# Down projection of a feed-forward network as seven block products in place of eight

### Which function is being tuned?

```python
x = x + (g_a * y_a + g_b * y_b) @ w_o
h = rms_norm(x, norm2_g)
f_gate, f_val = jnp.split(h @ w_up, 2, axis=-1)      # (rows, 2816) each
f_gate, new_f = causal_dwconv(f_gate, st_f, dw_f)    # three taps, per channel
x = x + (silu(f_gate) * f_val) @ w_down              # (rows, 2816) @ (2816, 1024)
y = rms_norm(x, final_g)
```

### What was edited?

For all groups but the last, the down projection is computed by a scheme with seven products of half blocks. The 256 inner channels (k-tiles 1 and 2), the 1024 output channels (two halves of 512) and the 1088 columns (two halves of 544) make 2 x 2 blocks A (weights) and B (values). Eight sums of blocks are formed first, S1 to S4 of weights and T1 to T4 of values; seven products of one weight block with one value block follow, each of 4 output blocks x 2 column halves of 272 x 3 hi/lo matmuls. A product of one output block goes to the upper 272 columns of two banks; four such pairs of banks form a ring over `X`, `Y` and `S`, and VectorE adds each product, 544 columns, to one of seven running targets: four blocks of the residual (C11, C12, C21, C22) and three extra sums (sum1, sum6, sum7). The sums are run through all ten groups and are joined into the residual once, in the last group; before the first group one block of the residual is subtracted from another so that the joins come out right. The last group keeps the plain form.

With it go these: the high and low parts of the sums and blocks are made by ScalarE and VectorE in new places; the low part of an up weight is written over the raw weight (`wf_lo`), so the next load into that slot waits for the unit that uses it (`load_up`); the down weights of a group are loaded after the previous down projection; the taps stand behind the adds and not between them; GpSimd clears the three sums; buffers are laid out anew.

```diff
+    HN, MH, MW = (W - P0) // 2, KD // 2, KD // 2 * P
+    M1, M2, M3, M4, M5, M6, M7 = range(7)
+    DOWN = [(m, j) for m in range(MH) for j in (M5, M1, M6, M2, M7, M3, M4)]
+    ND = len(DOWN)
+    RING = [CHUNKS + 1, 2 * CHUNKS, CHUNKS - 1, 0]
+    R0 = 512 - HN // 2
...
+        JOIN_AFTER = [(0, 2), (0, 5)]
...
-            with sp.Fori(0, G) as i:
...
+            def load_up(c, n0, i=0, in_place=True):
+                s = n0 % 2
+                if in_place:
+                    sp.wait_ge(unit_done, n0 - 1 + 4 * i)
+                else:
+                    sp.wait_ge(wlo_done, n0 - 1)
+                sp.dma_start(w_raw[:, s, :].rearrange("p (k c) -> p k c", k=KD),
+                             w_up_cols[:, :, bass.ds(c, P)]).then_inc(w_in[s], 16)
+            load_up(0, N_F, in_place=False)
+            load_up(DF, N_F + 1, in_place=False)
+            load_up(P, N_F + 2)
+            sp.wait_ge(hlo_done, KD)
+            load_down(0)
+            load_up(DF + P, N_F + 3)
+            with sp.Fori(1, G) as i:
+                load_up(2 * P * i, N_F, i)
+                load_up(DF + 2 * P * i, N_F + 1, i)
+                load_up(2 * P * i + P, N_F + 2, i)
+                sp.wait_ge(down_done, ND * i)
+                load_down(i)
+                load_up(DF + 2 * P * i + P, N_F + 3, i)
...
+            pool.wait_ge(hlo_done, KD)
+            pool.memset(sum7[:, :, :], 0.0).then_inc(sums_zero, 1)
+            pool.wait_ge(s_out, S_R2 + 2)
+            for total in (sum1, sum6):
+                pool.memset(total[:, :, :], 0.0).then_inc(sums_zero, 1)
...
+            def block_product(idx, m, j):
+                w_low, w_k, w_h = W_AT[j]
+                q_low, q_k, q_0, q_h = Q_AT[j]
+                rows = slice(m * P, (m + 1) * P)
+                for c in range(2):
+                    a, b = c * HN // 2, (c + 1) * HN // 2
+                    dst = XYS[:, RING[idx % len(RING)] + c, R0:512]
+                    pe.matmul(dst, wb_hi[:, w_h, rows], qb_hi[:, q_h, a:b], start=True, stop=False)
+                    pe.matmul(dst, wb_hi[:, w_h, rows], q_low[:, q_k, q_0 + a:q_0 + b], start=False, stop=False)
+                    last = pe.matmul(dst, w_low[:, w_k, rows], qb_hi[:, q_h, a:b], start=False, stop=True)
+                last.then_inc(down_done, 1)
...
-                pe.wait_ge(wdlo_done, group + 1)
-                pe.wait_ge(qlo_done, KB + 2 * KA + 2 * group + 2)
-                for m in range(KD):
-                    b, free, uses = ((Y, y_out, y_use), (X, x_out, x_use))[m % 2]
-                    pe.wait_ge(free, uses + m // 2)
-                    for c in range(CHUNKS):
-                        for k in range(2):
-                            last = products(b[:, c, third(c)[0] - c * CW:CW], down_weights(k, m), (q_hi, q_lo),
-                                            third(c), k, k == 0, k == 1)
+                pe.wait_ge(wdlo_done, 2 * group + 2)
+                pe.wait_ge(qblo_done, 4 * group + 4)
+                pe.wait_ge(y_out, y_use)
+                pe.wait_ge(s_out, S_R2 + 2)
+                for idx, (m, j) in enumerate(DOWN):
+                    if idx == 2:
+                        pe.wait_ge(x_out, x_use)
+                    if idx >= len(RING):
+                        pe.wait_ge(down_added, ND * group + idx - len(RING) + 1)
+                    block_product(idx, m, j)
...
-                unit(N_F, 4, i, x_out, xb, KD, h_hi, h_lo)
+                unit(N_F, 4, i, x_out, xb, KD, h_hi, h_lo, w_low=wf_lo)
                 down(i - 1, xb + 1, yb)
-                unit(N_F + 1, 4, i, y_out, yb + 4, KD, h_hi, h_lo)
-                unit(N_F + 2, 4, i, x_out, xb + 5, KD, h_hi, h_lo)
-                unit(N_F + 3, 4, i, y_out, yb + 5, KD, h_hi, h_lo, **value_unit)
+
+                pe.wait_ge(down_added, ND * i - 3)
+                unit(N_F + 1, 4, i, y_out, yb, KD, h_hi, h_lo, w_low=wf_lo, order=(1, 2, 0),
+                     before=lambda c: (lambda k: pe.wait_ge(down_added, ND * i)) if c == 0 else None)
+                unit(N_F + 2, 4, i, x_out, xb + 1, KD, h_hi, h_lo, w_low=wf_lo)
+                unit(N_F + 3, 4, i, y_out, yb + 1, KD, h_hi, h_lo, w_low=wf_lo, **value_unit)
...
+            def down_blocks_hi(g):
+
+                act.wait_ge(ws_done, 4 * g + 4)
+                act.activation(wb_hi[:, 0:4, :], wk[:, :, :], ACT.Copy).then_inc(wdhi_done, 1)
+                act.activation(wb_hi[:, 4:7, :], ws[:, :, :], ACT.Copy).then_inc(wdhi_done, 1)
+
+            def value_hi(g, u, use):
+                act.wait_ge(y_out, use)
+                if u == 0:
+                    act.activation(qb_hi[:, 0, :], qk[:, 0, P0:P0 + HN], ACT.Copy).then_inc(qbhi_done, 1)
+                    act.wait_ge(qt_done, 4 * g + 1)
+                    act.activation(qb_hi[:, 4, :], qt[:, 0, :], ACT.Copy).then_inc(qbhi_done, 1)
+                else:
+                    act.activation(qb_hi[:, 2:4, :].rearrange("p b n -> p (b n)"), qk[:, 1, P0:W],
+                                   ACT.Copy).then_inc(qbhi_done, 1)
+                    act.wait_ge(qt_done, 4 * g + 2)
+                    act.activation(qb_hi[:, 1, :], qk[:, 0, P0 + HN:W], ACT.Copy).then_inc(qbhi_done, 1)
+                    act.wait_ge(qt_done, 4 * g + 4)
+                    act.activation(qb_hi[:, 5:7, :], qt[:, 1:3, :], ACT.Copy).then_inc(qbhi_done, 1)
 
...
             with act.Fori(1, G - 1) as i:
-                yb = Y_F1 - 6 + 6 * i
+                yb = Y_F1 - 2 + 2 * i
                 split_hi(N_F + 2, 4, i)
                 silu(2 * i)
+                value_hi(i, 0, yb + 1)
                 split_hi(N_F + 3, 4, i)
-                split_down(i)
-                ffn_hi(2 * i, 0, y_out, yb + 5)
+                act.wait_ge(down_done, ND * i)
+                down_blocks_hi(i)
                 split_hi(N_F + 4, 4, i)
                 silu(2 * i + 1)
+                value_hi(i, 1, yb + 2)
                 split_hi(N_F + 5, 4, i)
-                ffn_hi(2 * i + 1, 1, y_out, yb + 6)
             i = G - 1
...
+            dve.tensor_tensor(stream[:, 0:MH, P0 + HN:W], stream[:, 0:MH, P0 + HN:W], stream[:, MH:KD, P0 + HN:W],
+                              ALU.subtract).then_inc(block_done, 1)
...
-            def add_down(g, m):
-
-                bk, out = ((Y, y_out), (X, x_out))[m % 2]
-                dve.wait_ge(down_done, KD * g + m + 1)
-                x = rows3(stream[:, m, :])
-                dve.tensor_tensor(x, bank(bk), x, ALU.add).then_inc(out, 1)
...
+            B11, B12, B21, B22 = (qk[:, k, P0 + n * HN:P0 + (n + 1) * HN] for k in range(2) for n in range(2))
+            T1, T2, T4, T3 = qt[:, 0, :], qt[:, 1, :], qt[:, 2, :], B12
+            A11, A21, A12, A22 = (wk[:, n, :] for n in range(4))
+            S1, S2, S4, S3 = ws[:, 0, :], ws[:, 1, :], ws[:, 2, :], A21
+
+            def down_sums(g):
+                dve.wait_ge(wd_in, 16 * g + 16)
+                dve.tensor_tensor(S1, A21, A22, ALU.add).then_inc(ws_done, 1)
+                dve.tensor_tensor(S3, A11, A21, ALU.subtract).then_inc(ws_done, 1)
+                dve.wait_ge(ws_done, 4 * g + 1)
+                dve.tensor_tensor(S2, S1, A11, ALU.subtract).then_inc(ws_done, 1)
+                dve.wait_ge(ws_done, 4 * g + 3)
+                dve.tensor_tensor(S4, A12, S2, ALU.subtract).then_inc(ws_done, 1)
+
+            def down_blocks_lo(g):
+                dve.wait_ge(wdhi_done, 2 * g + 1)
+                sub(wk_lo[:, :, :], wk[:, :, :], wb_hi[:, 0:4, :], wdlo_done)
+                dve.wait_ge(wdhi_done, 2 * g + 2)
+                sub(ws_lo[:, :, :], ws[:, :, :], wb_hi[:, 4:7, :], wdlo_done)
+
+            def first_sum(g, use):
+                dve.wait_ge(y_out, use)
+                dve.tensor_tensor(T1, B12, B11, ALU.subtract).then_inc(qt_done, 1)
+
+            def first_sum_lo(g):
+                dve.wait_ge(qbhi_done, 5 * g + 2)
+                sub(qt_lo[:, 0, :], T1, qb_hi[:, 4, :], qblo_done)
+
+            def other_sums(g, use):
+                dve.wait_ge(y_out, use)
+                dve.tensor_tensor(T3, B22, B12, ALU.subtract).then_inc(qt_done, 1)
+                dve.wait_ge(qt_done, 4 * g + 2)
+                dve.tensor_tensor(T2, T3, B11, ALU.add).then_inc(qt_done, 1)
+                dve.wait_ge(qt_done, 4 * g + 3)
+                dve.tensor_tensor(T4, B21, T2, ALU.subtract).then_inc(qt_done, 1)
+
+            def values_lo(g):
+                dve.wait_ge(qbhi_done, 5 * g + 4)
+                dve.wait_ge(qt_done, 4 * g + 4)
+                sub(qk_lo[:, 1, P0:W], qk[:, 1, P0:W], qb_hi[:, 2:4, :].rearrange("p b n -> p (b n)"), qblo_done)
+                sub(qk_lo[:, 0, P0:W], qk[:, 0, P0:W], qb_hi[:, 0:2, :].rearrange("p b n -> p (b n)"), qblo_done)
+                dve.wait_ge(qbhi_done, 5 * g + 5)
+                sub(qt_lo[:, 1:3, :], qt[:, 1:3, :], qb_hi[:, 5:7, :], qblo_done)
+
+            C11, C12 = stream[:, 0:MH, P0:P0 + HN], stream[:, 0:MH, P0 + HN:W]
```

(103 more changed lines are left out.)

201 lines of the change are left out of this document (98 added, 103 removed).

### Where does the old version spend its time?

How to read it: one execution, slowest core, us unless ns; L and a number is a source line. 1 busy time by engine, 2 the same in 40 slices (tenths; PEclk the granted TensorE clock), 3 DMA queues, 4 the chain that set the end, 5 groups by cost and what they waited for, 6 DMA issues and landing times.

```text
span 1473.0 us, 21071 instructions
## 1 busy us (share of the span) xinstructions
PE 1449.7 (98%) x8774; PEld 1442.1 (98%) x8774; DVE 798.9 (54%) x822; ACT 308.8 (21%) x329; POOL 25.7 (2%) x54
## 2 busy tenths in 40 slices
PE   6999999999999999999999999999999999999997
PEld 5999999999999999999999999999999999999997
DVE  5575898855642225346646363646464535364545
ACT  5321111111352224134111111111111111101012
POOL 3000000000000000000000000000000000000001
PEclk9999999999999999999999999999999999999999
DMA  5111111111022222111202020201010101010103
GB/s 190 52 43 43 44 43 43 32 52 45 29 72 72 71 71 65 43 43 66 79 15 71 14 71 14 71 20 65 28 57 28 57 28 57 28 57 28 62 2 122
DMA packets 107899, 77.18 MB, mean 52 GB/s; under 512 B 2470, under 2 KB 101528, under 8 KB 107864
## 3 DMA queue, kind: packets, MB, share of 16 engines
q1 hardware_dynamic: 106631, 72.22, 15.6%
q10 hardware_dynamic: 1232, 4.46, 0.9%
HBM read 72.04 MB, written 4.63 MB: 52 GB/s over the span
## 4 chain that ended last, share of the span: by engine, by line
PE 98%; DVE 1%; DMA 0%; POOL 0%; ACT 0%; issue 0%; SPq 0%
PE X L398 48%; PE Y L398 47%; PE S L560 1%; DMA xr<-in_x_prompt 0%; DVE out_rows L1354 0%; PE Y L453 0%; PE S L508 0%; PE S L666 0%; PE S L526 0%; PE Y L666 0%; POOL stats L376 0%; PE S L453 0%; DVE h_lo L955 0%; ACT h_hi L715 0%; DVE res L1363 0%
## 5 line engine op out<-in xcount | busy, mean ns | idle before, releaser
L398 PE MATMUL X<-h_hi,w_hi 128*128 128x364 f32 (+1 forms) x1056 | 347.6, 329 | 2.6 <-issue 2.4
L398 PE MATMUL X<-h_lo,w_hi 128*128 128x364 f32 (+1 forms) x1056 | 347.1, 329 | 0.0
L398 PE MATMUL X<-h_hi,w_lo 128*128 128x364 f32 (+1 forms) x1056 | 347.1, 329 | 0.0
L398 PE MATMUL Y<-h_hi,w_hi 128*128 128x364 f32 (+3 forms) x1056 | 347.0, 329 | 0.0
L398 PE MATMUL Y<-h_lo,w_hi 128*128 128x364 f32 (+3 forms) x1056 | 346.4, 328 | 0.0
L398 PE MATMUL Y<-h_hi,w_lo 128*128 128x364 f32 (+3 forms) x1056 | 346.3, 328 | 0.0
L955 DVE TENSOR_TENSOR w_lo<-w_raw,w_hi 128x1024 fp32r<-128x1024 f32 (+1 forms) x104 | 118.7, 1142 | 401.8 <-ACT w_hi L702 401.8
L702 ACT ACTIVATE w_hi<-w_raw 128x1024 fp32r<-128x1024 f32 (+1 forms) x104 | 103.3, 994 | 769.5 <-PE Y L398 461.6
L398 PEld LDWEIGHTS X<-h_hi,w_hi 128*128 128x128 f32 x1056 | 199.3, 189 | 3.4 <-issue 2.8
L398 PEld LDWEIGHTS X<-h_lo,w_hi 128*128 128x128 f32 x1056 | 199.1, 189 | 0.0
L398 PEld LDWEIGHTS Y<-h_hi,w_hi 128*128 128x128 f32 x1056 | 198.5, 188 | 0.6 <-issue 0.5
(11 more groups left out here) (166 smaller groups left out, 1379.2 us busy)
## 6 DMA issues: line engine op xcount, KB each, us to landing
w_raw<-in_w_up SPq DMA_DIRECT2D x44, 512.0 KB, 3.7
w_raw<-in_w_in SPq DMA_DIRECT2D x36, 512.0 KB, 3.6
mid<-in_w_down SPq DMA_DIRECT2D x11, 1024.0 KB, 5.8
xr<-in_x_prompt SPq DMA_DIRECT2D x8, 512.0 KB, 4.3
xr<-in_x_prompt ACTq DMA_DIRECT2D x8, 512.0 KB, 4.2
w_raw<-in_w_o SPq DMA_DIRECT2D x8, 512.0 KB, 3.4
out_y_prompt<-out_rows SPq DMA_DIRECT2D x8, 512.0 KB
w_raw<-in_w_b_out SPq DMA_DIRECT2D x8, 256.0 KB, 2.6
```

What stands on the lines that cost most here:

```text
L398: done = pe.matmul(dst, w, act[:, k, cols[0]:cols[1]], start=(first and p == 0), stop=(last and p == 2))
```

### How fast was the old version?

| | us |
|---|---|
| median of three runs | 1474.42 |
| the profiled execution | 1475.11 |
| its span in the trace | 1473.0 |
| TensorE busy, matmuls | 1449.7 |
| VectorE busy | 798.9 |
| ScalarE busy | 308.8 |
| GpSimd busy | 25.7 |

### What was expected?

TensorE's matmuls were taken as the bound, busy 71.45 of 71.45 us in a group. Ten groups -27.0, start +0.8 and end +3.15 give -23.05 against 1474.42, about 1451.4, stated as 1451.5; range 1446 to 1462.

### Did it help?

The kernel now needs 1.5% less time.

The kernel takes 1452.3 us (median of 4 runs, 1452.04 to 1452.88) where it took 1474.56 in the same comparison (4 runs, 1473.93 to 1475.0): ratio 0.985, 95% interval 0.9833 to 0.9867. The forecast was 1451.5, between 1446 and 1462.

The account below looks back on a forecast made before the run.

Parts of the forecast that it names:

- The matmul of 272 columns: Down projection: 272-column matmuls start 124.6 ns apart, between 106.8 (one column) and 146.3 (320 columns).
- Rival (a): Down projections: a weight load no longer hidden below 320 columns makes matmuls 135 ns apart; 1469 us in all; 7%.
- The group: Each of ten groups: 2.90 us less from fewer matmul columns, 0.2 lost at the start, so 2.70 gained.
- the hole: Start of each down projection: the third product waits for VectorE's gate, 0.2 us per group (0 to 0.4).
- VectorE's pace: Down projection: adds of 0.722 us start about 0.63 apart, under TensorE's 0.748 per product, so they cost nothing.
- Rival (b): Down projections: adds without overlap take 0.88 us each and set the pace; 1501 us in all; 5%.
- The covers in the groups: Within groups: VectorE's added work stays hidden; the thinnest cover, before the next down projection, is 4.5 us.
- rival (c): One-off chains or a thin cover in the groups cost 6 us more; 1457.5 us in all; 9%.
- the one-off losses: Losses that come once: 0.8 us in the first group and 3.15 us in the last.
- The start: First group: low weights for the fourth unit come late behind VectorE's sums, 0.8 us lost (0 to 1.5).
- The end: Last group: joins delay the final down projection by 1.2 us and the first output transposes by 1.95; together 3.15.
- rival (d): Ten down projections: new waits bring TensorE's clock to 1.2 GHz, doubling their time; about 1660 us in all; 1%.

Follow-up runs that it names:

- 136 and 208 columns: Changed kernel with each down-projection matmul and add of the ten groups cut from 272 to 136 or 208 columns: 1431.93 and 1431.76 us (one run each).

### Why the prediction held, by its steps

**The matmul of 272 columns.** Forecast 124.6 ns by the line of the earlier trace rows, measured 125.2. The line held although it had no point below 320 columns, since 272 still lies above the floor. That the spacing is the larger of the two and not their sum was assumed, and came right. The floor itself was misread: 106.8 is a mean over the 18 steps of the earlier trace rows, of which the first took 0.02 us; the other 17 took 111.8 each, as 136 and 208 columns do. This touched only the lower end of the interval: at 111.7 a down projection would be 18.8 us, not 17.9. Rival (a) falls, with 125.2 against its 135. What it named, a floor that is no longer hidden below some width, does exist, but it begins to count below 272 columns and not below 320.

**The group.** Forecast 2.70 us less, measured 26.30 / 10 = 2.63. The 0.6 ns per matmul are 0.10 of it the wrong way, and the hole, 0.15 for 0.2, gives back 0.05.

**VectorE's pace.** Forecast adds of 0.722, started 0.63 apart where VectorE is behind; measured 0.72 and 0.63. Rival (b) set 0.84 per add as what eats the gain; by its own count (28 adds and 1.45 for the gate, against 23.83) it would be 0.80. Either is far off: even two adds of half the size fit into 0.75.

**The covers in the groups.** VectorE's load came to 55 us, 3 above the forecast. The thinnest cover still was there: in the group from 728.82 on, the last low part for the next down projection is done at 793.16 and that one starts at 797.52, 4.4 us later for a forecast of 4.5. The two are these lines, of VectorE's timeline and of TensorE's:

```profile
791.88 1.28 DVE L1073 TENSOR_TENSOR qt_lo<-qt,qb_hi 128x1088 fp32r<-128x1088 f32 x1
```

```profile
797.52 0.29 PE L710 MATMUL XYS<-qb_hi,wb_hi 128*128 128x272 f32 x1
```

So rival (c) falls: the covers gave nothing back, and the one-off losses came to 4.00 us (1.38 and 2.62) for a forecast of 3.95.

**The start.** Forecast 0.8, measured 1.62. The step that failed is the clause that GpSimd's clearing costs nothing because it lies 40 us ahead of its use. It looked at who waits for the sums, not at what the clearing does to its neighbour. It delays VectorE by 1.1 us; without it 0.50 are lost, less than worked out, so the forecast of 0.8 lay between two errors of opposite sign. (The chain counts four sums where the code has five; from the end of the value to that of the low weights it still came out right, 5.07 us for 5.05.) The Trainium skill (SBUF — State Buffer, "SBUF: two separate sides") says that VectorE and GpSimd share a port pair that one of them holds for a whole instruction, while the other stands; VectorE asks for it in certain modes, or with two SBUF inputs against a GpSimd instruction that reads SBUF. The rows agree in all four cases: the tap and the copies stood behind the clearing (1.91 for 0.78), the low part with two SBUF inputs didn't (1.22 beside an instruction that reads nothing), the low parts stood behind GpSimd's joins (6.01 for 2.28), and adds with an input in PSUM didn't (0.56). That the tap and the copies run in such a mode no row shows.

**The end.** Forecast 3.15, measured 2.62. The final down projection starts 1.20 after the state's transposes (1405.66 to 1406.86), where it was 0.03 (from 1430.58): 1.17 for a forecast of 1.2. The first turn of the output transposes takes 2.31 us (1416.37 to the next product at 1418.68) where it took 0.79 (from 1440.18): 1.5 for 1.95. In TensorE's timeline of the kernel before, these are the two products that follow:

```profile
1430.61 0.42 PE L398 MATMUL X<-q_hi,wd_hi 128*128 128x384 f32 x1
...
1440.97 0.42 PE L398 MATMUL X<-q_hi,wd_hi 128*128 128x384 f32 x1
```

That term was mis-sized by 0.4, as TensorE transposes six blocks while it waits, and needs the seventh first, not the eighth.

**The clock.** Granted 1.00 in the group and 0.999 over the span: rival (d) did not come. The three waits that the change brought TensorE are 1.5 us at the longest.

Against the medians the forecast is 0.8 us low: 0.7 of it is the ten groups; the start, 0.6 more than forecast by the table, and the end, 0.5 less, nearly cancel.

### What carries over to other kernels?

Where one engine is busy without a gap, a change is worth what it takes from that engine: count its instructions at the spacing of neighbouring widths, and check that the new width stays above the floor of that spacing. Read the floor from a narrow stream without its first step. Then follow the other engines only at the seams, the first and the last round, where the work added has no round before it to hide in. When work goes to GpSimd, look at what VectorE runs beside it and where its inputs lie: two joins cost nothing beside adds from PSUM; three more, beside subtractions with both inputs in SBUF and beside copies, cost 15 us.

### What did the runs show of the hardware that was not expected?

Three streams of matmuls with a load of 128x128 each, of 1, 136 and 208 columns, have one spacing, 111.7 or 111.8 ns; at 272 the columns decide (125.2). That it is the load that sets this floor is argued and not shown: no run leaves the loads out.

The joins on GpSimd cost more than their waits. With five of them, TensorE stood 8.5 us, and then 4.6; after each the granted clock was at 0.50, which is 1.2 GHz, for 3.4 and for 5.4 us, and 384-column matmuls were 0.32 us apart (17 in 5.40) in place of 0.175 (columns as in the earlier trace rows, of PE alone):

```profile
1401.75:1405.10 3.35, 3.35 (x10) 0.50 0.02 5
1405.12:1411.80 6.68, 6.68 (x39) 0.99 0.00 0
...
1420.20:1425.60 5.40, 5.40 (x17) 0.50 0.03 8
```

That was about 1.5 and 2.5 us more (10 and 17 matmuls at 0.145 each). With the two waits, less the 0.92 and 0.95 that the changed kernel has there, it makes 15.2 of the 15.0 us lost. The three waits that the change itself brought left the granted clock at 1.00 in the 3.4 us behind each.
